# Closing the last row slot by column halves at each boundary, and the epilogues that follow it

### What does this kernel compute?

```python
for l in range(DEPTH):                                   # DEPTH = 2
    h = swiglu(rmsnorm(x, ffn1_pre_g[l]), ffn1_w_in[l], ffn1_w_out[l])
    x = x + 0.5 * rmsnorm(h, ffn1_post_g[l])
    h = hybrid_mixer(rmsnorm(x, mix_pre_g[l]), ...)
    x = x + rmsnorm(h, mix_post_g[l])
    h = swiglu(rmsnorm(x, ffn2_pre_g[l]), ffn2_w_in[l], ffn2_w_out[l])
    x = x + 0.5 * rmsnorm(h, ffn2_post_g[l])
...
h = h + rmsnorm_2(mix, g_post_mix[i])
v_ = rmsnorm_2(h, g_pre_mlp[i])
a = jax.nn.relu(jnp.einsum('bsd,df->bsf', v_, w_up[i]))
ff = jnp.einsum('bsf,fd->bsd', a * a, w_down[i])
h = h + rmsnorm_2(ff, g_post_mlp[i])
gate = jax.nn.sigmoid(jnp.einsum('bsd,de->bse', h, w_ple_gate[i]) + b_ple_gate[i])
ple = jnp.einsum('bsk,kd->bsd', p[i], w_ple_proj[i])
h = h + rmsnorm_2(gate * ple, g_post_ple[i])
```

### What was edited?

`last_rows` finishes the last slot half by half: for each tile all matmuls of column half 0, then all of half 1, each half with a signal of its own (`rows_done` counts three; the fourth is `slot_used`). ACT's squares of the post-norm wait for each half on its own, and VectorE's gain multiplication of a half follows the square of that half. At a boundary VectorE's gain for tile 1 moves behind the pre-scaling of tile 0, and the splitting of u for tile 0 is interleaved with it; the remainder of the slot after the next two (`rest(n + 2)`) moves behind the splitting of tile 1. The matmuls of the identity ahead of each `turn` are gone (those at the very start stay). The gate's end goes half by half on ACT and VectorE: sum, sigmoid, product, gain of one half, then of the next.

```diff
--- before.py
+++ after.py
@@ -44,7 +44,6 @@
 FFN2 = MIX0 + sum(n for _, n in STAGES)
 SLOTS = FFN2 + FFN_SLOTS
 RAW, SPLIT = 3, 3
-WARM_TURN = 6
 
 
 MC = {"xa": 0, "ya": 1024, "q": 2048, "k": 3072, "v": 4096, "g": 6144, "sb": 8192, "sc": 9216,
@@ -289,7 +288,7 @@
         head_mm = signal("head_mm", 1)
         head_rows = signal("head_rows", 2)
         head_turned = signal("head_turned", 1)
-        rows_done = signal("rows_done", 1, -1)
+        rows_done = signal("rows_done", 3, -3)
         post_sum = signal("post_sum", 4, -4)
         gained = signal("gained", 4, -4)
         post_scale = signal("post_scale", 2, -2)
@@ -645,17 +644,14 @@
                 if n in EARLY:
                     head(EARLY[n])
 
-            def post_squares(g, tt, by):
-
-                for q in (2 * tt, 2 * tt + 1):
-                    if q == 0:
-                        act.wait_ge(rows_done.sem, rows_done.at(g, 1))
-                    elif q == 2:
-                        act.wait_ge(slot_used, ENTRY[g])
-                    else:
-                        act.wait_ge(gained.sem, gained.at(g, q))
-                    A(a5[:, 512 * q:512 * q + 512], row_bank(g, q), ACT.Square, scale=D ** -0.5 / by,
-                      accum_out=post_ss[:, q:q + 1]).then_inc(post_sum.sem, 1)
+            def post_square(g, q, by):
+
+                if q < 3:
+                    act.wait_ge(rows_done.sem, rows_done.at(g, q + 1))
+                else:
+                    act.wait_ge(slot_used, ENTRY[g])
+                A(a5[:, 512 * q:512 * q + 512], row_bank(g, q), ACT.Square, scale=D ** -0.5 / by,
+                  accum_out=post_ss[:, q:q + 1]).then_inc(post_sum.sem, 1)
 
             def pre_squares(g, tt):
                 for q in (2 * tt, 2 * tt + 1):
@@ -681,9 +677,11 @@
                 A(mul2[:, tt, :], ps[:, 4 + 2 * tt, :], ACT.Copy).then_inc(head_rows.sem, 1)
 
             def boundary(g, by):
-                post_squares(g, 0, by)
+                post_square(g, 0, by)
+                post_square(g, 1, by)
                 pre_squares(g, 0)
-                post_squares(g, 1, by)
+                post_square(g, 2, by)
+                post_square(g, 3, by)
                 u_heads(g, 0)
                 head(ENTRY[g] + 2)
                 pre_squares(g, 1)
@@ -947,20 +945,19 @@
                             act.wait_ge(b["sq_ready"], p - 1)
                         A(act2[:, p % 2, :], ps[:, (9 + p) % 4, :], ACT.Relu).then_inc(b["relu_ready"], 1)
                     early(n)
-            post_squares(G_GATE, 0, 1.0)
-            u_heads(G_GATE, 0)
-            post_squares(G_GATE, 1, 1.0)
+            for q in range(2 * TT):
+                post_square(G_GATE, q, 1.0)
+                if q == 2:
+                    u_heads(G_GATE, 0)
             head(B_GATE + 2)
             u_heads(G_GATE, 1)
             head(B_GATE + 3)
-            for tt in range(TT):
-                for q in (2 * tt, 2 * tt + 1):
-                    act.wait_ge(b["gate_in"], q + 1)
-                    A(a3[:, 512 * q:512 * q + 512], a3[:, 512 * q:512 * q + 512], ACT.Sigmoid).then_inc(b["gate_ready"], 1)
-                for q in (2 * tt, 2 * tt + 1):
-                    act.wait_ge(b["gated"], q + 1)
-                    A(a5[:, 512 * q:512 * q + 512], a3[:, 512 * q:512 * q + 512], ACT.Square, scale=D ** -0.5,
-                      accum_out=post_ss[:, q:q + 1]).then_inc(b["ple_sum"], 1)
+            for q in range(2 * TT):
+                act.wait_ge(b["gate_in"], q + 1)
+                A(a3[:, 512 * q:512 * q + 512], a3[:, 512 * q:512 * q + 512], ACT.Sigmoid).then_inc(b["gate_ready"], 1)
+                act.wait_ge(b["gated"], q + 1)
+                A(a5[:, 512 * q:512 * q + 512], a3[:, 512 * q:512 * q + 512], ACT.Square, scale=D ** -0.5,
+                  accum_out=post_ss[:, q:q + 1]).then_inc(b["ple_sum"], 1)
 
 
         @block.vector
@@ -995,14 +992,8 @@
 
             def gain_half(g, q):
 
-                tt = q // 2
-                if q % 2 == 0:
-                    dve.wait_ge(post_sum.sem, post_sum.at(g, q + 1))
-                elif tt == 0:
-                    dve.wait_ge(rows_done.sem, rows_done.at(g, 1))
-                else:
-                    dve.wait_ge(slot_used, ENTRY[g])
-                V.tensor_tensor(rescaled[:, tt, halves(q)], row_bank(g, q), gain_row[:, halves(q)], ALU.mult)\
+                dve.wait_ge(post_sum.sem, post_sum.at(g, q + 1))
+                V.tensor_tensor(rescaled[:, q // 2, halves(q)], row_bank(g, q), gain_row[:, halves(q)], ALU.mult)\
                  .then_inc(gained.sem, 1)
 
             def add(g, q):
@@ -1028,33 +1019,36 @@
                     V.tensor_scalar(rescaled[:, tt, halves(q)], rescaled[:, tt, halves(q)], pre_rs[:, tt:tt + 1], None,
                                     ALU.mult).then_inc(pre_scaled.sem, 1)
 
+            def u_rest(g, tt, half):
+                dve.wait_ge(u_head.sem, u_head.at(g, 2 * tt + half + 1))
+                ks, tok = slice(4 * half, 4 * half + 4), slice(P * tt, P * tt + P)
+                V.tensor_tensor(u_lo[:, ks, tok], turned(g, tt, half).rearrange("p (k n) -> p k n", n=P),
+                                u_hi[:, ks, tok], ALU.subtract).then_inc(u_ready.sem, 1)
+
             def u_rests(g, tt):
-                for half in range(2):
-                    dve.wait_ge(u_head.sem, u_head.at(g, 2 * tt + half + 1))
-                    ks, tok = slice(4 * half, 4 * half + 4), slice(P * tt, P * tt + P)
-                    V.tensor_tensor(u_lo[:, ks, tok], turned(g, tt, half).rearrange("p (k n) -> p k n", n=P),
-                                    u_hi[:, ks, tok], ALU.subtract).then_inc(u_ready.sem, 1)
+                u_rest(g, tt, 0)
+                u_rest(g, tt, 1)
 
             def boundary(g):
                 n = ENTRY[g]
                 dve.wait_ge(gain_loaded.sem, gain_loaded.at(g, 16))
+                gain_half(g, 0)
                 gain_half(g, 1)
-                gain_half(g, 0)
                 add(g, 0)
                 add(g, 1)
                 dve.wait_ge(pre_gain_loaded.sem, pre_gain_loaded.at(g, 16))
                 pre_gains(g, 0)
-                gain_half(g, 3)
                 pre_scales(g, 0)
                 gain_half(g, 2)
-                u_rests(g, 0)
+                u_rest(g, 0, 0)
+                gain_half(g, 3)
+                u_rest(g, 0, 1)
                 add(g, 2)
                 add(g, 3)
                 pre_gains(g, 1)
                 pre_scales(g, 1)
-                rest(n + 2, 0)
                 u_rests(g, 1)
-                rest(n + 2, 1)
+                rest(n + 2)
                 rest(n + 3)
                 rest(n + 4)
 
@@ -1405,13 +1399,14 @@
                     early(n)
             g = G_GATE
             dve.wait_ge(gain_loaded.sem, gain_loaded.at(g, 16))
+            gain_half(g, 0)
             gain_half(g, 1)
-            gain_half(g, 0)
             add(g, 0)
             add(g, 1)
+            gain_half(g, 2)
+            u_rest(g, 0, 0)
+            u_rest(g, 0, 1)
             gain_half(g, 3)
-            u_rests(g, 0)
-            gain_half(g, 2)
             add(g, 2)
             add(g, 3)
             rest(B_GATE + 2, 0)
@@ -1426,22 +1421,19 @@
             def columns(a, q):
                 return a[:, 512 * q:512 * q + 512]
 
-            def gate_sums(tt):
-                if tt == 0:
-                    dve.wait_ge(b["gate_rows"], 1)
+            def gate_sum(q):
+                if q < 3:
+                    dve.wait_ge(b["gate_rows"], q + 1)
                 else:
                     dve.wait_ge(slot_used, B_END)
-                for q in (2 * tt, 2 * tt + 1):
-                    V.tensor_tensor(columns(a3, q), ps[:, q, :], columns(a2, q % 2), ALU.add).then_inc(b["gate_in"], 1)
-
-            def products(tt):
-                for q in (2 * tt, 2 * tt + 1):
-                    dve.wait_ge(b["gate_ready"], q + 1)
-                    V.tensor_tensor(columns(a3, q), columns(a0, q), columns(a3, q), ALU.mult).then_inc(b["gated"], 1)
-                for q in (2 * tt, 2 * tt + 1):
-                    dve.wait_ge(b["gated"], q + 1)
-                    V.tensor_tensor(columns(a4, q), columns(a3, q), columns(gain_row, q % 2), ALU.mult)\
-                     .then_inc(b["ple_gained"], 1)
+                V.tensor_tensor(columns(a3, q), ps[:, q, :], columns(a2, q % 2), ALU.add).then_inc(b["gate_in"], 1)
+
+            def product(q):
+                dve.wait_ge(b["gate_ready"], q + 1)
+                V.tensor_tensor(columns(a3, q), columns(a0, q), columns(a3, q), ALU.mult).then_inc(b["gated"], 1)
+                dve.wait_ge(b["gated"], q + 1)
+                V.tensor_tensor(columns(a4, q), columns(a3, q), columns(gain_row, q % 2), ALU.mult)\
+                 .then_inc(b["ple_gained"], 1)
 
             def final_add(q):
                 dve.wait_ge(b["ple_gained"], q + 1)
@@ -1449,14 +1441,13 @@
```

(30 more changed lines are left out.)

### What did one profiled run look like?

The page is one execution under the profiler, slowest core; times in us unless marked ns, Lnnn a source line. Parts: engine busy times, 40 slices in busy tenths (PEclk is TensorE's granted clock), DMA queues, the critical chain, the costliest instruction groups (busy, mean ns, idle before and its releaser), DMA issues.

```text
span 2054.2 us, 31600 instructions
## 1 busy us (share of the span) xinstructions
PE 2023.5 (99%) x13404; PEld 1848.5 (90%) x13404; DVE 1318.7 (64%) x1617; ACT 969.8 (47%) x1334; POOL 102.6 (5%) x211
## 2 busy tenths in 40 slices
PE   9999999999999999999999999999999999999997
PEld 8888998999999888888889999999988889989986
DVE  7656778457556664766569755565667556666565
ACT  5445465344434543544454643343444445654443
POOL 1003000000000000100200000000010101010000
PEclk9999999999999999999999999999999999999999
DMA  7556355534556455555564464455655655354552
GB/s 253 198 187 212 126 189 198 185 124 165 196 179 209 155 196 194 173 196 198 186 200 159 153 218 147 146 185 185 205 181 170 229 199 171 126 166 172 184 200 81
DMA packets 282027, 369.54 MB, mean 180 GB/s; under 512 B 6679, under 2 KB 253751, under 8 KB 281886
## 3 DMA queue, kind: packets, MB, share of 16 engines
q1 hardware_dynamic: 276864, 352.34, 51.2%
q0 software_dynamic: 4528, 14.85, 2.3%
q10 hardware_dynamic: 494, 0.32, 0.1%
HBM read 366.28 MB, written 1.08 MB: 179 GB/s over the span
## 4 chain that ended last, share of the span: by engine, by line
PE 94%; DVE 4%; ACT 2%; issue 1%; POOL 0%; DMA 0%; DVEq 0%; POOLq 0%; ACTq 0%
PE ps L1505 22%; PE ps L1488 15%; PE ps L1476 13%; PE ps L1478 13%; PE ps L1477 13%; PE ps L1489 7%; PE ps L1558 4%; DVE w_lo L978 1%; PE ps L1532 1%; DVE u L1035 1%; PE ps L1632 1%; DVE a L1136 1%; ACT u L672 1%; PE ps L1817 1%; PE ps L1540 0%
## 5 line engine op out<-in xcount | busy, mean ns | idle before, releaser
L978 DVE TENSOR_TENSOR w_lo<-raw,w_hi 128x1024 fp32r<-128x1024 f32 (+1 forms) x658 | 766.6, 1207 | 326.6 <-ACT w_hi L638 325.7
L638 ACT ACTIVATE w_hi<-raw 128x1024 fp32r<-128x1024 f32 (+1 forms) x658 | 652.8, 1041 | 393.7 <-PE ps L1505 205.2
L1476 PE MATMUL ps<-u,w_hi 128*128 128x256 f32 x1712 | 491.5, 287 | 1.6 <-DVE w_lo L978 1.5
L1478 PE MATMUL ps<-u,w_lo 128*128 128x256 f32 x1712 | 484.4, 283 | 0.0
L1477 PE MATMUL ps<-u,w_hi 128*128 128x256 f32 x1712 | 484.3, 283 | 0.0
L1488 PE MATMUL ps<-u,w_hi 128*128 128x512 f32 x1280 | 451.1, 397 | 0.0
L1489 PE MATMUL ps<-u,w_lo 128*128 128x256 f32 x1280 | 359.2, 281 | 0.0
L1476 PEld LDWEIGHTS ps<-u,w_hi 128*128 128x128 f32 x1712 | 328.4, 192 | 5.1 <-issue 4.6
L1477 PEld LDWEIGHTS ps<-u,w_hi 128*128 128x128 f32 x1712 | 328.4, 192 | 2.4 <-issue 1.9
L1478 PEld LDWEIGHTS ps<-u,w_lo 128*128 128x128 f32 x1712 | 328.4, 192 | 0.0
L1488 PEld LDWEIGHTS ps<-u,w_hi 128*128 128x128 f32 x1280 | 240.3, 188 | 58.6 <-issue 0.8
(11 more groups left out here) (263 smaller groups left out, 2278.4 us busy)
## 6 DMA issues: line engine op xcount, KB each, us to landing
raw<-in_w_mix_in_dram SPq DMA_DIRECT2D x112, 1024.0 KB, 5.0
raw<-in_ffn_w_in_dram SPq DMA_DIRECT2D x88, 1024.0 KB, 5.0
raw<-in_ffn_w_out_dram SPq DMA_DIRECT2D x40, 1024.0 KB, 4.8
raw<-in_w_ret_out_dram SPq DMA_DIRECT2D x16, 1024.0 KB, 5.1
raw<-in_w_up_dram SPq DMA_DIRECT2D x16, 1024.0 KB, 5.4
raw<-in_w_down_dram SPq DMA_DIRECT2D x16, 1024.0 KB, 4.9
raw<-in_w_in_dram SPq DMA_DIRECT2D x9, 1024.0 KB, 5.7
raw<-in_w_lru_out_dram SPq DMA_DIRECT2D x8, 1024.0 KB, 5.2
```

What stands on the lines that cost most here:

```text
L638: A(parts(n)[0][:, part], raw[i % RAW][:, part], ACT.Copy).then_inc(heads_done, 1)
L978: V.tensor_tensor(parts(n)[1][:, part], raw[i % RAW][:, part], parts(n)[0][:, part], ALU.subtract)\
L1476: M(dst[a], hi[:, k, c], act_hi[:, k0 + k, :], start=first and k == 0, stop=False)
L1478: ins = M(dst[a], lo[:, k, c], act_hi[:, k0 + k, :], start=False, stop=last and k == KD - 1)
```

### How fast was the old version?

| | before |
|---|---|
| time, median of 3 runs | 2057.03 us (2056.74 to 2057.04) |
| profiled execution: time, span | 2055.96 us, 2054.2 us |
| granted TensorE clock | 0.999 |
| busy share of the span: PE, PEld, DVE, ACT, POOL | 99%, 90%, 64%, 47%, 5% |
| chain that ended last: PE, DVE, ACT, issue | 94%, 4%, 2%, 1% |

### What was predicted before the run?

TensorE (99% busy) was taken to bound the kernel, with chains on ACT, DVE and POOL deciding at seven boundaries. Sum: 2057.0 - 6.4 (boundaries) + 3.0 (end) = 2053.6 us, range 2051.9 to 2055.9.

### What happened to the run time?

The edit hardly moved the run time (-0.18%).

The changed kernel took 2053.81 us (median of 20 runs, 2051.92 to 2055.14) against 2057.26 us (median of 20, 2055.86 to 2058.41) before: a ratio of 0.9982, with a 95% interval of 0.9976 to 0.9989, so 3.5 us less. The profiled execution took 2051.93 us.

A forecast was written before the change was run, and what follows sets the result against it.

The forecast's parts named there:

- The chain up to the scaling: At a boundary, first token tile: squaring the first half early starts the scaling 0.80 us sooner, 1825.42 instead of 1826.22.
- The gain of a boundary: At seven sublayer boundaries: first transpose near 1825.93 instead of 1826.85, 0.92 us sooner, all kept, 6.4 us off.
- The end: Gate's end by halves: 2.2 us more for each of two tiles, started 1.36 us sooner, net +3.0 us.
- The gate's transposes: At the final gate, which has no warming matmuls and waits for its remainders either way: no gain.
- The clock as the way to slower: Without warming matmuls the clock falls; some 5 us of matmuls behind seven boundaries at half speed, about 2089 us; slower: 0.08.

### Why was the prediction right in its number, and where its steps missed?

**The outcome.** Forecast were 2053.6 us, 3.4 us less than before; measured were 2053.81 us, 3.5 less. In two traces whose feed-forwards ran at the same rates, the changed kernel was 3.45 us ahead at the last addition: 0.35 from the first entry, 5.54 from seven boundaries (0.77 to 0.81 each), and 2.44 given back at the end. The main cause of the gain is a set of three edits at the boundaries. ACT squares the first half of tile 0 while TensorE still accumulates the second; VectorE takes its gain for tile 1, which waits for TensorE's last row, behind the scaling of tile 0 instead of ahead of it; and the 1.34 us of warming matmuls no longer stand between the rows and the transposes. The first two bring the scaling to 0.11 us before the end of the rows (0.71 after it before), and the third lets TensorE use that. Neither side is worth much alone: with only the warming matmuls taken out of the kernel before, the trace showed 0.0 us won at the boundaries, and TensorE waited 9.0 us, seven times up to 1.3, for the scaling instead. With the halves and the new order of VectorE but the warming matmuls kept, the kernel took 2059.8 us, and a boundary won 0.12 to 0.2 us. The halves and the new order were not run apart.

**The chain up to the scaling: right in size, with one holder left out.** The forecast was 0.80 us sooner, from the distance between the two squares. Relative to the end of the rows it came from +0.71 to -0.11 us, 0.82 sooner. But in the kernel before two things ended just as the scaling started (1826.22): POOL's scale, at 1826.18, which comes from the squares, and VectorE's gain for tile 1, at 1826.24, which cannot start before TensorE's last row. The forecast followed the first alone. Earlier squares with the gain left in its place would have found VectorE busy until 0.7 us after the rows; that is read from the trace, and no run has it.

**The gain of a boundary: right in kind, too large.** The forecast was 0.92 us each, 6.4 in all. The first transpose did start 0.90 us sooner, 0.44 us after the rows instead of 1.34. But TensorE now arrives before the second half of the tile is scaled, and its first four transposes take 0.67 us where they took 0.58. What is kept is 0.79 us, 5.5 in all. The term was sized up to the first transpose instead of the first head matmul.

**The first entry: missed.** The sum had seven boundaries, and the warming matmuls stand at eight entries. At the first one nothing precedes them that they could hide behind, so their whole time is on the chain: the first transposes came at 13.48 instead of 15.36 us. Twelve such matmuls take 1.34 us. What two traces show beside that is not of the change: the gain row can land 1.1 us later, and the matmuls at the start run at half their later rate until a moment between 9.9 and 12.1 us (11.1 in the kernel before, 10.0 and 12.1 in two traces of the changed one). So 1.88 us were won between the first two traces, and 0.35 where both came late in the changed kernel.

**The end: right in sign, too large.** The forecast was a loss of 3.0 us: 2.2 us more for each tile, less 1.36 us for the earlier start. The chain confirms 5.57 us from the first sum to the end of the last square, against 3.46 (5.6 was forecast). But the time from one tile's first sum to the next one's grew only from 6.21 to 8.12 us, by 1.9, because the first POOL operation behind the squares took 0.30 us instead of 0.51. Two tiles cost 3.8, less 1.36, so 2.4 us. With the end alone put back to pairs of halves, the kernel took 2049.67 us, 3.1 us less than the changed kernel beside it, and its trace lost nothing at the end.

**The gate's transposes: right.** No gain was forecast there, and the difference between the traces was -5.89 us before and behind them.

**Why the number held all the same.** Terms at their measured sizes give 0.35 to 1.88 + 5.5 - 2.4, so 3.4 to 5.0 us of gain, and 4.4 with the first entry at its twelve matmuls' 1.34; the forecast had 6.4 - 3.0. The two overestimates and the forgotten entry cancel in part, which is luck. The medians (3.5 us apart in one comparison, 4.2 in the other) lie in that span. They can't be divided further, because an execution also varies by what is not of the change: each stretch of 6 to 13 wide slots runs at 5.55 or 5.65 us a slot, 0.7 to 1.4 us apart, the first gain row lands up to 1.1 us later, and the first matmuls reach their full rate up to 2.2 us later.

**The clock as the way to slower: real, but wrong in size and place.** The forecast named a fall of the granted clock without warming matmuls, with some 5 us lost at each of seven boundaries. In five traces of the changed kernel no boundary shows one. In the kernel before without its warming matmuls, where TensorE idled 1.3 us ahead of the transposes and not 0.5, one of three traces shows it at one boundary: the granted clock was 0.52 for 3.4 us, which is the lower of the two levels (1.2 GHz), 42 head matmuls took 6.71 instead of 5.27 us, and 1.43 us were lost. That kernel's median (2057.11 us) was no better than before, though its fastest trace was 1.9 us ahead; whether such falls made its executions of 2061 us is open. The Trainium skill (TensorE: Matmul & The Clock Gate, section "What's actually happening") says that the gate passes half or all of the pulses, depending on how busy TensorE has been recently. The trace agrees: 0.52 followed a stretch in which TensorE was busy 1.48 of 3.80 us. The same stretch left the clock at 1.00 in another execution, so the busy time there did not decide it alone. That the shorter idle time is what kept the clock up in the changed kernel is argued, not shown: one fall in 21 passes of a boundary against none in 35 can be chance.

### What carries over to other kernels?

Filler work ahead of a wait costs nothing as long as the wait is longer, and taking it out gives nothing by itself; it has to go together with what shortens the wait, and a run of one edit alone that wins nothing does not make that edit useless. Where a step starts just as two others end, both have to move: look at what its own engine was doing, and not only at the chain that feeds it. Splitting a stage into halves pays where a producer is still busy with the second half (seven boundaries, 0.8 us each), and it costs where the consumers form a ring of sum, sigmoid and product in one engine's order that used to overlap (2.4 us at the end). Count the places of an edit from the calls of the helper, not from the places that one has in mind: the eighth was worth about 1.3 us.

### What did the hardware show unexpectedly?

- The same wide slots (matmuls of 512 and 256 columns in turn) run at 5.547 or 5.653 us a slot, constant over a whole stretch of 6 to 13 slots, and which of the two differs between executions of one kernel, at a granted clock of 1.00. The later stretches of each feed-forward had 5.654 us in every trace. What chooses the rate stays open.
- A fall of the granted clock to 0.52 for 3.4 us came in one execution of three at a boundary with 1.3 us of idle time ahead of the transposes, and the same boundary kept 1.00 in the first trace with the same busy time.
- The 48 matmuls of the identity at the start took between 6.93 and 7.91 us in the traces. In every trace they ran at half their later rate up to a moment that differed between executions of one kernel (near 10.0, 10.4, 10.8, 11.3 and 12.1 us in the five of the changed kernel), with the granted clock's row at 1.00 all the while, so that row does not show this. With 12 more they took 9.35 us where the gain row came early (doubling near 11.1) and 8.61 us where it came late (near 10.9).
